# Down projection of the last block: one 512-column product for the high weights in place of two of 256

## The chip, the cores and the metric

The kernel runs on one core of a Trainium2 chip. The metric is the device time of one execution in microseconds (us). Three runs of the kernel before took 3606.94, 3612.01 and 3613.98 us; the median is 3612.01 us.

## The reference

Two transformer blocks follow each other on 256 tokens of width 2048, all in fp32. The second ends in a gated feed-forward layer with a short convolution and then a last norm:

```python
h2 = _modulate(_rmsnorm(x, norm2_w[l]), sh2, s2)
x = x + g2 * _conv_ffn(h2, w_up[l], conv_w[l], conv_b[l], w_down[l])
return _rmsnorm(x, final_w)

def _conv_ffn(h, w_up, conv_w, conv_b, w_down):
    g, u = jnp.split(h @ w_up, 2, axis=-1)
    ...
    return (jax.nn.silu(g) * u) @ w_down        # [256, 5632] @ [5632, 2048]
```

The change is in the last matrix product, `@ w_down`, and in how its result is added to `x` with the gate `g2`.

## The kernel before

Activations lie transposed: features on the 128 partitions, the 256 tokens along the free axis. A product of 128 x 128 weights (loaded into TensorE) with 128 x 256 activations (streamed) gives 128 output features for 256 tokens. `hT` holds the running sum in 16 chunks of that shape.

To keep fp32's precision at the pace of the faster type fp32r, a weight w and an activation h are each cut into a high part, rounded to fp32r, and a low part, what is left. A block of 128 x 128 weights then takes three products into one sum: w_high by h_high, w_high by h_low, w_low by h_high. They are lines 1166 to 1168, in the helper `piece`, which most stages share. Each product has its own weight load, also where two in a row use the same weights.

The down projection has 16 outputs of 128 features; each sums over 5632 = 44 x 128 inputs, so 44 blocks, 704 in all. Weights come in 64 tiles of 11 blocks (704 KB), four tiles for one output, through a ring of four slots; SyncE issues the transfers, each once TensorE has used the tile that lay there. A tile is handled in three pieces of 4, 4 and 3 blocks. For each piece ScalarE copies the weights to fp32r (L605, into `w_parts_ff`, room for eight pieces); VectorE subtracts that from the original, which leaves the low part in the ring (L1712, `ring_low`); TensorE waits for this (`lo_ready`) and multiplies. ScalarE waits for room by `piece_used` or `acc_full`, which the last product of a piece raises. The activations are `hidden`, laid out as 44 chunks of a high and a low half, 256 columns each, next to each other: `hidden_both[:, k, 0, :]` is `HH`, `hidden_both[:, k, 1, :]` is `HL`.

The sums lie in PSUM banks 0 to 3 in turn, in the first 256 of a bank's 512 columns. VectorE evicts one with `down_out` (L2277): gate times sum plus `hT`. In VectorE's order (`down_turn`) the subtractions for tile u + 2 come first; after tile 3, 7, 11 and 15 of a turn follows an eviction. Four outputs are a turn; three turns are one loop on each engine, the fourth is written out, with the squares for the last norm between (`add_squares` L1662 on VectorE, `square` on ScalarE). Behind the last output TensorE sums squares (L1215, L1208), then come mean, root, reciprocal (L1651, L605, L1656) and the scaling of 16 chunks (L2301).

VectorE's own order of writes and reads is kept by `Chain`: `link` counts an instruction's end on a semaphore and waits for it. In a loop `enter` and `leave` tell it how many such counts one turn has.

Products of 512 columns in fp32r exist elsewhere: the second block's input projection has 11 tiles whose activations are 512 tokens wide (context and input together), also by lines 1166 to 1168.

Of the kernel before, what the change touches and what calls it, by code (L numbers as in the profile page):

```python
# [6 lines left out]
ALU = mybir.AluOpType  # L7
# [7 lines left out]
P = 128  # L15
T = 256
# [31 lines left out]
FF = 5632 // P  # L48

RING = 4  # L50
BANKS = 4
# [3 lines left out]
DEEP = 2 * PIECES  # L55
# [20 lines left out]
PB = 4  # L76
# [12 lines left out]
OUTS = {}  # L89
# [10 lines left out]
SPLIT, USED = {}, {}  # L100
# [87 lines left out]
def build_program(nc, A, out):  # L188
    with ExitStack() as ctx:
        def sb(name, shape, dt=F32):  # L190
            return ctx.enter_context(nc.sbuf_tensor(name, shape, dt))

        def sem(name):
            return ctx.enter_context(nc.semaphore(name))

        hT = sb("hT", [P, KC, T])
# [4 lines left out]
        mod2 = sb("mod2", [P, 96])  # L201
# [14 lines left out]
        ring_low = nc.alloc_sbuf_tensor_at("ring_low", [P, RING, D], F32R, offset=nc.lookup_mloc("ring").addr)[:]  # L216

        def split_room(name, kb, *shape):

            return nc.alloc_sbuf_tensor_at(name, [P, *shape], F32R, offset=arena_at + int(kb * 1024))[:]  # L220
        ps = ctx.enter_context(nc.psum_tensor("ps", [P, 8, 512], F32))
# [114 lines left out]
        hidden_both = split_room("hidden", 32, FF, 2, T)  # L336
        HH, HL = hidden_both[:, :, 0, :], hidden_both[:, :, 1, :]
        WF = split_room("w_parts_ff", 120 + APART, DEEP, PB * P)
# [35 lines left out]
        acc_free = sem("acc_free")  # L374
# [80 lines left out]
        lo_ready = sem("lo_ready")  # L455
# [668 lines left out]
        def _(pe):  # L1124
            mm = nc.tensor.matmul
# [12 lines left out]
            def blocks(to, slot, n, moving, at=0):  # L1138

                for k in range(n):  # L1140
                    ins = mm(to, ring[:, slot % RING, (at + k) * P:(at + k + 1) * P], moving(k),  # L1141
                             start=(k == 0), stop=(k == n - 1))
                return ins
# [7 lines left out]
            def tokens_first(slot, b, src, n, tbs, at=0):  # L1151

                for tb in range(tbs):
                    for k in range(n):
                        ins = mm(ps[:, b, tb * P:(tb + 1) * P], src[:, k, tb * P:(tb + 1) * P],
                                 ring[:, slot, (at + k) * P:(at + k + 1) * P], start=(k == 0), stop=(k == n - 1))
                return ins

            def piece(to, parts, m, wait, slot, at, first, n, high, low, k_all):

                pe.wait_ge(lo_ready, wait)
                for b in range(n):
                    k = first + b
                    w_high = parts[:, m, b * P:(b + 1) * P]
                    w_low = ring_low[:, slot, (at + b) * P:(at + b + 1) * P]
                    mm(to, w_high, high(k), start=(k == 0), stop=False)  # L1166
                    mm(to, w_high, low(k), start=False, stop=False)  # L1167
                    ins = mm(to, w_low, high(k), start=False, stop=(k == k_all - 1))  # L1168
                return ins
# [35 lines left out]
            def sum_squares(name, c, ready, sqd, b=4, last=False):  # L1205

                pe.wait_ge(sq_ready, SQUARES[name] + ready)
                ins = mm(ps[:, b, 0:T], ones, sqd[:, c, :], start=(c == 0), stop=(c == KC - 1))  # L1208
                if last:
                    ins.then_inc(sum_ready, 1)  # L1210

            def sum_added(name, sqd, b=4):

                pe.wait_ge(squares_added, SUMS_ADDED[name])
                mm(ps[:, b, 0:T], ones, sqd[:, 0, :], start=True, stop=False)  # L1215
# [38 lines left out]
            for k in range(KC):  # L1254
                pe.wait_ge(x1_ready, k + 1)
                for j in range(PIECES):
                    pe.wait_ge(lo_ready, 16 + SPLIT["qk"] + PIECES * k + j + 1)
                    for t in range(PB):
                        u = PB * j + t
                        to, cols = ps[:, u // 2, (u % 2) * T:(u % 2 + 1) * T], slice(t * P, (t + 1) * P)  # L1260
                        w_high = W1[:, (PIECES * k + j) % DEEP, cols]
                        w_low = ring_low[:, k % RING, u * P:(u + 1) * P]
                        mm(to, w_high, XH1[:, k, :], start=(k == 0 and u % 2 == 0), stop=False, skip_group_check=True)
                        mm(to, w_high, XL1[:, k, :], start=False, stop=False, skip_group_check=True)
                        ins = mm(to, w_low, XH1[:, k, :], start=False, stop=(k == KC - 1), skip_group_check=True)
# [140 lines left out]
            for i in range(NBLK // 2):  # L1406
                for n in range(2 * OHB):
# [4 lines left out]
                    for q in range(OHT):  # L1412
                        ins = mm(ps[:, 4 + j, q * P:(q + 1) * P], oh1[j][:, q, :], oh2[j][:, q, :],
                                 start=True, stop=True)
# [3 lines left out]
            for u in range(16):  # L1418
                bank(OUTS["first"] + u)
                for j in range(PIECES):  # L1420
                    if u == 0:
                        pe.wait_ge(at_ready, PB * (j + 1) + TWO)
                    ins = piece(ps[:, (OUTS["first"] + u) % BANKS, 0:T], WP, (PIECES * u + j) % DEEP,
                                16 + SPLIT["first"] + PIECES * u + j + 1, u % RING, PB * j, PB * j, PB,
                                lambda k: FH[:, k, :], lambda k: FL[:, k, :], KC)
# [83 lines left out]
            for t in range(2):  # L1509
                tile = TILES["ukv"] + t  # L1510
                pe.wait_ge(w_slot[tile % RING], 16 * (tile // RING + 1))
                for n in range(8):
                    o = OUTS["ukv"] + 8 * t + n
                    bank(o)
                    if t == 0:
                        ins = blocks(ps[:, o % BANKS, :], tile, 2, lambda k: ckv[:, k, :], at=2 * n)
                    else:
                        ins = tokens_first(tile % RING, o % BANKS, ckv, 2, 4, at=2 * n)
# [42 lines left out]
            for s in range(32 + 1):  # L1561
# [7 lines left out]
                if s in (19, 21):  # L1569
                    b = (s - 19) // 2  # L1570
# [3 lines left out]
                    for j in range(2):  # L1574
                        ins = mm(ps[:, 1 + 2 * j, :], ones, sq8[:, 4 * b + 2 * j:4 * b + 2 * j + 2, :],
                                 start=True, stop=True)
# [19 lines left out]
                up_tiles(i, 0)  # L1596
            pe.wait_ge(hid_done, 1)

            def down_tiles(i, last=False):

                for n in range(4):
                    pe.wait_ge(acc_free, i * 4 + (OUTS["down"] + n + 1))
                    for p in range(12):
                        blocks_n = PB if p % 3 < 2 else 3
                        ins = piece(ps[:, (OUTS["down"] + n) % BANKS, 0:T], WF, (12 * n + p) % DEEP,
                                    i * 48 + (16 + SPLIT["down"] + 12 * n + p + 1),
                                    p // 3, PB * (p % 3), 11 * (p // 3) + PB * (p % 3), blocks_n,
                                    lambda k: HH[:, k, :], lambda k: HL[:, k, :], FF)
                        ins.then_inc(piece_used if p < 11 else acc_full, 1)
                    if last and n == 3:  # L1610
                        sum_added("f2", X)
                        for c in range(ADDED, KC):
                            sum_squares("f2", c, c - 8, X, last=(c == KC - 1))
# [7 lines left out]
        def _(dve):  # L1621
            ch = Chain(dve, dve_done)
            vv = nc.vector
# [81 lines left out]
            def low(parts, ready, u, slot, n=PIECES * PB, pieces=PIECES):  # L1705

                for j in range(pieces):
                    w = min(PB, n - PB * j) * P
                    m = (pieces * u + j) % DEEP
                    cols = slice(j * PB * P, j * PB * P + w)  # L1710
                    dve.wait_ge(hi_ready, ready + j)
                    vv.tensor_tensor(ring_low[:, slot, cols], ring[:, slot, cols], parts[:, m, 0:w].bitcast(F32),  # L1712
                                     ALU.subtract).then_inc(lo_ready, 1)
# [56 lines left out]
            at = 40  # L1770
# [14 lines left out]
            for j in range(3):  # L1785
                ins = vv.memset(pads[j], 0.0)
# [56 lines left out]
            for t in range(8):  # L1843
                g = ga if t % 2 == 0 else gb
                if t >= 6:
                    low(WO, SPLIT["wo"] + PIECES * (t - 6) + 1, t - 6, t - 6)
                for n in range(4):
                    o, c = OUTS["branch"] + 4 * t + n, 4 * (t // 2) + n
                    dve.wait_ge(acc_full, o + 1)
                    vv.tensor_tensor(g[:, c, :], g[:, c, :], ps[:, o % BANKS, 0:T], ALU.mult).then_inc(acc_free, 1)  # L1850
                if t % 2:
                    c = 4 * (t // 2)
# [26 lines left out]
            for n in range(17):  # L1879
                if n:  # L1880
                    low(WO if n < 15 else WP, SPLIT["wo"] + PIECES * (n + 1) + 1, n + 1, (n + 1) % RING)
                    c, o = n - 1, OUTS["wo"] + n - 1
# [134 lines left out]
            for u in range(1, 17):  # L2017
# [4 lines left out]
                c, o = u - 1, OUTS["first"] + u - 1  # L2022
# [166 lines left out]
            for s in range(32):  # L2189
# [4 lines left out]
                if s in (20, 22):  # L2194
                    b = (s - 20) // 2
# [24 lines left out]
            for n in range(1, 17):  # L2220
                low(WO2 if n < 15 else WF, SPLIT["wo2"] + PIECES * (n + 1) + 1, n + 1, (n + 1) % RING)
                c, o = n - 1, OUTS["wo2"] + n - 1
# [50 lines left out]

            def down_out(i, n):
                dve.wait_ge(acc_full, i * 4 + (OUTS["down"] + n + 1))
                c = i * 4 + n
                vv.scalar_tensor_tensor(hT[:, c, :], ps[:, (OUTS["down"] + n) % BANKS, 0:T],  # L2277
                                        mod2[:, bass.ds(i * 4 + 80 + n, 1)] if not isinstance(i, int) else
                                        mod2[:, 4 * i + 80 + n:4 * i + 81 + n], hT[:, c, :],
                                        ALU.mult, ALU.add).then_inc(acc_free, 1)  # L2280

            def down_turn(i, last=False):
                for u in range(16):
                    if u + 2 < 16 or not last:
                        low(WF, i * 48 + (SPLIT["down"] + 3 * (u + 2) + 1), u + 2, (u + 2) % RING, n=11, pieces=3)
                    if u % 4 == 3:
                        down_out(i, u // 4)
                    if last and u >= 3:
                        c = u - 2
                        add_squares("f2", c, c // 4 + 1 if c < 12 else c - 8, X)  # L2290

            for u in range(2):
                low(WF, SPLIT["down"] + 3 * u + 1, u, u, n=11, pieces=3)
            with dve.Fori(0, 3) as i:
                down_turn(i)
            down_turn(3, last=True)
            dve.wait_ge(acc_free, BANKS + OUTS["end"])
            mean("f2")
# [137 lines left out]
```

## Time and profile before

| | us |
|---|---|
| median of three runs (3606.94 to 3613.98) | 3612.01 |
| span of the profiled execution, first to last instruction | 3609.8 |
| TensorE matmuls busy | 3486.6 (97%) |
| VectorE busy | 2539.8 (70%) |
| ScalarE busy | 1736.5 (48%) |
| mean granted clock of TensorE | 0.990 |

The page gives no whole time for the profiled execution beside its span.

How to read it: PE is TensorE's matmuls, PEld its weight loads, which run beside them; DVE is VectorE, ACT ScalarE, POOL GpSimd. L1166 is line 1166 of the kernel. A group of instructions has its line, engine, operation, output and inputs by name, the tile of the array and the shapes, and the count (x704); behind the bar stand busy us in all and the mean ns of one, and behind the second bar the us for which the engine stood idle just before, with who ended it. The duration of a matmul reaches beyond the start of the next; its end is modelled. In a row of a stretch each engine has its busy us and the number of its instructions (x...) that touch the stretch; the granted clock follows, then the mean busy share of the 16 DMA engines and GB/s. In the chain of waits each piece is shown with start, length and what it was.

### The profile page before, as it was taken

Reading aid. Unit: us, or ns where it says so; the run is one execution under the profiler, and the core shown is the slowest. Engines: PE = TensorE matmul, PEld = TensorE weight load, DVE = VectorE, ACT = ScalarE, POOL = GpSimd, SP = SyncE. Lnnn points to the kernel's source line nnn. Section 1 sums busy time; section 2 is a strip of 40 time slices with the busy share of each in tenths; the row PEclk is TensorE's granted clock in tenths of the full one; section 3 lists DMA queues with packets and bytes.
Section 4 is the critical chain, followed back from the end, with each engine's and each line's share of the span. In section 5 each row is a group of like instructions: output and inputs, shape, how many; then the busy total and the mean of one; then the engine's idle time right before and its main releaser. Section 6 shows DMA issues by size and latency. Waiting matters only on the chain.

```text
span 3609.8 us, 70305 instructions
## 1 busy us (share of the span) xinstructions
PE 3486.6 (97%) x27334; PEld 3340.3 (93%) x27334; DVE 2539.8 (70%) x4334; ACT 1736.5 (48%) x3177; POOL 116.6 (3%) x209
## 2 busy tenths in 40 slices
PE   6899999999999999999999999999998999999998
PEld 5898889998899999999999999888966999999998
DVE  7876535888658797878787888743356677667555
ACT  4541113546855454545545445642255555555444
POOL 0001100000100000000000000000000000000000
PEclk9999999999999999999999999999999999999999
DMA  9979875754666868677877777532211455555554
GB/s 396 394 266 363 341 291 215 272 180 146 221 257 240 310 247 303 256 296 264 301 266 286 281 268 281 188 131 90 94 47 36 160 202 195 189 197 190 178 194 161
DMA packets 118196, 829.40 MB, mean 230 GB/s; under 512 B 13104, under 2 KB 13232, under 8 KB 26800
## 3 DMA queue, kind: packets, MB, share of 16 engines
q1 hardware_dynamic: 88416, 619.20, 47.1%
q0 software_dynamic: 29520, 206.58, 15.2%
q8 instruction: 181, 2.97, 0.3%
q14 instruction: 79, 0.65, 0.0%
HBM read 806.86 MB, written 16.78 MB: 228 GB/s over the span
## 4 chain that ended last, share of the span: by engine, by line
PE 88%; DVE 6%; ACT 2%; DMA 2%; issue 1%; POOL 0%; SPq 0%; DVEq 0%; ACTq 0%
PE ps L1166 23%; PE ps L1168 23%; PE ps L1167 23%; PE ps L1141 9%; PE ps L1244 1%; DVE arena L1722 1%; PE ps L1246 1%; PE ps L1247 1%; ACT arena L605 1%; DVE ring_low L1712 1%; DMA gates_scratch<-arena 1%; DMA ring<-in_w_in 1%; PE ps L1555 1%; PE ps L1193 0%; DMA gates_scratch<-cb 0%
## 5 line engine op out<-in xcount | busy, mean ns | idle before, releaser
L605 ACT ACTIVATE w_parts<-ring 128x512 fp32r<-128x512 f32 x1288 | 795.5, 633 | 920.3 <-PE ps L1168 671.5
L1712 DVE TENSOR_TENSOR ring_low<-ring,w_parts 128x512 fp32r<-128x512 f32 x1288 | 833.9, 690 | 406.8 <-ACT w_parts L605 363.1
L1168 PE MATMUL ps<-x_high,ring_low 128*128 128x256 f32 (+1 forms) x3840 | 1081.9, 282 | 0.0
L1168 PEld LDWEIGHTS ps<-x_high,ring_low 128*128 128x128 f32 x3840 | 721.7, 188 | 7.7
L1166 PE MATMUL ps<-x_high,w_parts 128*128 128x256 f32 (+1 forms) x2464 | 702.7, 285 | 4.5 <-ACT arena L605 3.5
L1167 PE MATMUL ps<-x_low,w_parts 128*128 128x256 f32 (+1 forms) x2464 | 701.4, 285 | 0.0
L1712 DVE TENSOR_TENSOR ring_low<-ring,w_parts_ff 128x512 fp32r<-128x512 f32 (+1 forms) x544 | 356.0, 674 | 202.1 <-ACT w_parts_ff L605 193.9
L1166 PE MATMUL ps<-at_high,w_parts 128*128 128x256 f32 x1792 | 494.6, 276 | 0.0
L1167 PE MATMUL ps<-at_low,w_parts 128*128 128x256 f32 x1792 | 494.6, 276 | 0.0
L1168 PE MATMUL ps<-at_high,ring_low 128*128 128x256 f32 x1792 | 494.6, 276 | 0.0
L605 ACT ACTIVATE w_parts_ff<-ring 128x512 fp32r<-128x512 f32 (+1 forms) x544 | 333.1, 621 | 319.0 <-PE ps L1168 246.2
L1166 PEld LDWEIGHTS ps<-x_high,w_parts 128*128 128x128 f32 x2464 | 463.4, 188 | 12.2 <-ACT arena L605 3.7
L1167 PEld LDWEIGHTS ps<-x_low,w_parts 128*128 128x128 f32 x2464 | 463.3, 188 | 8.2
L1166 PE MATMUL ps<-x_high,w_parts_ff 128*128 128x256 f32 x1376 | 379.8, 276 | 0.0
L1167 PE MATMUL ps<-x_low,w_parts_ff 128*128 128x256 f32 x1376 | 379.8, 276 | 0.0
L1141 PE MATMUL ps<-arena,ring 128*128 128x256 f32 (+1 forms) x1536 | 343.4, 384 | 0.6 <-ACT arena L605 0.6
L1166 PEld LDWEIGHTS ps<-at_high,w_parts 128*128 128x128 f32 x1792 | 336.4, 188 | 0.0
L1167 PEld LDWEIGHTS ps<-at_low,w_parts 128*128 128x128 f32 x1792 | 336.4, 188 | 0.0
L1168 PEld LDWEIGHTS ps<-at_high,ring_low 128*128 128x128 f32 x1792 | 336.4, 188 | 0.0
L1141 PEld LDWEIGHTS ps<-arena,ring 128*128 128x128 f32 x1536 | 290.2, 190 | 47.7 <-issue 9.1
L605 ACT ACTIVATE arena<-ps 128x256 f32<-128x256 f32 (+2 forms) x310 | 133.6, 437 | 325.8 <-PE ps L1141 249.4
L1166 PEld LDWEIGHTS ps<-x_high,w_parts_ff 128*128 128x128 f32 x1376 | 258.3, 188 | 0.0
(283 smaller groups left out, 6307.3 us busy)
## 6 DMA issues: line engine op xcount, KB each, us to landing
ada<-in_ada POOLq DMA_DIRECT2D x144, 1024.0 KB, 6.6
ring<-in_peer_down SPq DMA_DIRECT2D x128, 1024.0 KB, 4.9
ring<-in_peer_up SPq DMA_DIRECT2D x128, 1024.0 KB, 6.3
ring<-in_w_in SPq DMA_DIRECT2D x102, 1024.0 KB, 6.8
ring<-in_w_up SPq DMA_DIRECT2D x88, 1024.0 KB, 4.8
ring<-in_w_down SPq DMA_DIRECT2D x64, 704.0 KB, 4.1
arena<-in_ada SPq DMA_DIRECT2D x32, 1024.0 KB, 8.6
arena<-in_ada POOLq DMA_DIRECT2D x16, 1024.0 KB, 7.9
```

The costliest lines, as they stand in the source:

```text
L605: return nc.scalar.activation(*a, **k)
L1141: ins = mm(to, ring[:, slot % RING, (at + k) * P:(at + k + 1) * P], moving(k), start=(k == 0), stop=(k == n - 1))
L1166: mm(to, w_high, high(k), start=(k == 0), stop=False)
L1167: mm(to, w_high, low(k), start=False, stop=False)
L1168: ins = mm(to, w_low, high(k), start=False, stop=(k == k_all - 1))
L1244: mm(to, high[:, k, tok], w_high, start=(k == 0 and tb % 2 == 0), stop=False, skip_group_check=True)
L1246: mm(to, low[:, k, tok], w_high, start=False, stop=False, skip_group_check=True)
L1247: ins = mm(to, high[:, k, tok], w_low, start=False, stop=(k == KC - 1), skip_group_check=True)
L1555: ins = mm(ps[:, 7, (u % 2) * P:(u % 2 + 1) * P], vv[:, kb, h * P:(h + 1) * P], wt2[u % 2][:, kb * P:(kb + 1) * P], start=(kb == 0), stop= ...
L1712: vv.tensor_tensor(ring_low[:, slot, cols], ring[:, slot, cols], parts[:, m, 0:w].bitcast(F32), ALU.subtract).then_inc(lo_ready, 1)
L1722: vv.tensor_tensor_reduce(ada0[r % 4], ada0[r % 4], cb[:, 0, :], 1.0, 0.0, ALU.mult, ALU.add, mod1[:, 16 * j + k:16 * j + k + 1]).then_inc ...
```

## The change

In the down projection alone `piece` is replaced by `wide_piece`. One product takes the high weights with both halves of `hidden[k]`, 512 columns, into a whole bank; a second takes the low weights with the high half into the bank's first 256 columns. So columns 0 to 255 hold w_high by h_high plus w_low by h_high, and columns 256 to 511 hold w_high by h_low. In the very last block of an output the order is turned, so that the wide product comes last. `down_out` adds the two halves to `hT` one after the other, linked by `Chain`; the bank is freed after the second. The loop on VectorE gets `ch.enter(i, 4)` and `ch.leave(3)` for that.

```diff
+            def wide_piece(bank_of, m, wait, slot, at, first, n):
+
+                pe.wait_ge(lo_ready, wait)
+                for b in range(n):
+                    k = first + b
+                    w_high = WF[:, m, b * P:(b + 1) * P]
+                    w_low = ring_low[:, slot, (at + b) * P:(at + b + 1) * P]
+                    both_parts = hidden_both[:, k, :, :].rearrange("p a b -> p (a b)")
+                    if k < FF - 1:
+                        mm(ps[:, bank_of, :], w_high, both_parts, start=(k == 0), stop=False)
+                        ins = mm(ps[:, bank_of, 0:T], w_low, HH[:, k, :], start=False, stop=False)
+                    else:
+                        mm(ps[:, bank_of, 0:T], w_low, HH[:, k, :], start=False, stop=False)
+                        ins = mm(ps[:, bank_of, :], w_high, both_parts, start=False, stop=True)
+                return ins
...
-                        blocks_n = PB if p % 3 < 2 else 3
-                        ins = piece(ps[:, (OUTS["down"] + n) % BANKS, 0:T], WF, (12 * n + p) % DEEP,
-                                    i * 48 + (16 + SPLIT["down"] + 12 * n + p + 1),
-                                    p // 3, PB * (p % 3), 11 * (p // 3) + PB * (p % 3), blocks_n,
-                                    lambda k: HH[:, k, :], lambda k: HL[:, k, :], FF)
+                        ins = wide_piece((OUTS["down"] + n) % BANKS, (12 * n + p) % DEEP,
+                                         i * 48 + (16 + SPLIT["down"] + 12 * n + p + 1),
+                                         p // 3, PB * (p % 3), 11 * (p // 3) + PB * (p % 3), PB if p % 3 < 2 else 3)
...
-                c = i * 4 + n
-                vv.scalar_tensor_tensor(hT[:, c, :], ps[:, (OUTS["down"] + n) % BANKS, 0:T],
-                                        mod2[:, bass.ds(i * 4 + 80 + n, 1)] if not isinstance(i, int) else
-                                        mod2[:, 4 * i + 80 + n:4 * i + 81 + n], hT[:, c, :],
-                                        ALU.mult, ALU.add).then_inc(acc_free, 1)
+                c, b = i * 4 + n, (OUTS["down"] + n) % BANKS
+                g = mod2[:, bass.ds(i * 4 + 80 + n, 1)] if not isinstance(i, int) else mod2[:, 4 * i + 80 + n:4 * i + 81 + n]
+                ch.link(vv.scalar_tensor_tensor(hT[:, c, :], ps[:, b, 0:T], g, hT[:, c, :], ALU.mult, ALU.add))
+                vv.scalar_tensor_tensor(hT[:, c, :], ps[:, b, T:2 * T], g, hT[:, c, :], ALU.mult, ALU.add)\
+                    .then_inc(acc_free, 1)
...
             with dve.Fori(0, 3) as i:
+                ch.enter(i, 4)
                 down_turn(i)
+            ch.leave(3)
             down_turn(3, last=True)
```

## Rows read from the trace of the kernel before

**Rows 1.** Page, busy time: engine, busy us, share, instructions

```profile
PE 3486.6 (97%) x27334; PEld 3340.3 (93%) x27334; DVE 2539.8 (70%) x4334; ACT 1736.5 (48%) x3177; POOL 116.6 (3%) x209
```

**Rows 2.** Page, the chain that ended last, by engine

```profile
PE 88%; DVE 6%; ACT 2%; DMA 2%; issue 1%; POOL 0%; SPq 0%; DVEq 0%; ACTq 0%
```

**Rows 3.** Groups by line, 3355.06 to 3595: shapes, count, busy us, mean ns, idle

```profile
L1166 PE MATMUL ps<-hidden,w_parts_ff 128*128 128x256 f32 x704 | 194.4, 276 | 2.2 <-DVE ring_low L1712 2.2
L1167 PE MATMUL ps<-hidden,w_parts_ff 128*128 128x256 f32 x704 | 194.3, 276 | 0.0
L1168 PE MATMUL ps<-hidden,ring_low 128*128 128x256 f32 x704 | 194.3, 276 | 0.0
```

**Rows 4.** Four stretches: us; PE, PEld, DVE, ACT, POOL busy; clock; DMA

```profile
3400.00:3580.00 180.00, 180.00 (x1590) 180.00 (x1590) 100.97 (x166) 89.04 (x149) 0.00 (x0) 1.00 0.59 193
3355.06:3594.42 239.36, 239.36 (x2111) 239.36 (x2112) 132.29 (x218) 114.72 (x193) 0.00 (x0) 1.00 0.56 183
2396.00:2411.00 15.00, 15.00 (x135) 15.00 (x134) 9.81 (x17) 8.05 (x15) 0.00 (x0) 1.00 0.61 211
2450.00:2500.00 50.00, 50.00 (x217) 40.47 (x216) 21.11 (x27) 14.28 (x24) 0.00 (x0) 1.00 0.23 84
```

**Rows 5.** Waits, 3355 to 3595: us in total, times, longest us

```profile
DVE ring_low L1712 <- ACT w_parts_ff L605: 97.8, 133, 2.7
ACT w_parts_ff L605 <- DMA ring<-in_w_down: 66.4, 58, 2.7
...
PEld ps L1166 <- DVE ring_low L1712: 2.4, 1, 2.4
PE ps L1166 <- DVE ring_low L1712: 2.2, 1, 2.2
```

**Rows 6.** Groups by line, TensorE, 2450 to 2500: wide products alone

```profile
L1168 PE MATMUL ps<-x_high,ring_low 128*128 128x512 f32 x73 | 29.0, 397 | 0.0
L1166 PE MATMUL ps<-x_high,w_parts 128*128 128x512 f32 x72 | 28.3, 393 | 0.0
L1167 PE MATMUL ps<-x_low,w_parts 128*128 128x512 f32 x72 | 28.2, 392 | 0.0
```

**Rows 7.** Groups by line, 2361.80 to 2361.95: first wide product behind narrow ones

```profile
L1166 PE MATMUL ps<-x_high,w_parts 128*128 128x512 f32 x1 | 0.4, 388 | 0.0
```

**Rows 8.** Groups by line, 2395.20 to 2395.30: first narrow product behind wide ones

```profile
L1168 PE MATMUL ps<-x_high,ring_low 128*128 128x512 f32 x1 | 0.4, 398 | 0.0
L1166 PE MATMUL ps<-x_high,w_parts 128*128 128x256 f32 x1 | 0.3, 281 | 0.0
```

**Rows 9.** Chain in order of time, fp32 products: start us, us, what

```profile
2618.77 5.18 PE ps L1141 x24
2625.66 13.73 PE ps L1141 x32
```

**Rows 10.** Timeline, VectorE, 3369.8 to 3372: start us, us, instruction, idle before

```profile
3370.50 0.48 DVE L2277 SCALAR_TENSOR_TENSOR hT<-ps,mod,hT 128x256 f32 x1
3371.74 0.69 DVE L1712 TENSOR_TENSOR ring_low<-ring,w_parts_ff 128x512 fp32r<-128x512 f32 x1 [0.75 <-ACT w_parts_ff L605]
```

**Rows 11.** Timeline, VectorE: two linked instructions outside a loop

```profile
3353.41 0.29 DVE L2255 CAST hidden<-const 128x256 fp32r<-128x256 f32 x1
3353.74 0.42 DVE L2256 TENSOR_TENSOR hidden<-const,hidden 128x256 fp32r<-128x256 f32 x1
```

**Rows 12.** Chain in order of time, its end

```profile
3594.59 0.13 PE ps L1168
...
3594.81 0.48 DVE hT L2277
3595.29 0.34 DVE arena L1662
...
3595.68 0.70 PE ps L1215 x2
```

## The prediction

> **What bounds the kernel now.** I read the page first. TensorE is busy for 97% of the span [rows 1] and 88% of the chain that ended last is its matmuls [rows 2]. So only a change in the pace of the matmuls, or in what stands before the first or behind the last of a stage, can move the time.
>
> Then the last block's down projection alone. It runs from the first product on `hidden` at 3355.06 us to the start of the last at 3594.42 us: 239.36 us for 704 blocks of three products [rows 3, 4], which is 340.0 ns a block, 113.3 ns a product. The mean of 276 ns that a row shows for one product is not its price, since products overlap: the price is the distance from start to start. Between the two lies a constant, 276 - 113 = 163 ns, with which I read the other rows. TensorE was idle for 2.2 us ahead of the stage and never again in it [rows 3, 5]; the clock was at its upper level, 1.00, throughout [rows 4]. The feeders have room: VectorE is busy for 132 of 239 us and ScalarE for 115 [rows 4]. ScalarE did wait 66 us for weights and VectorE 98 us for ScalarE, but of all that TensorE saw the one 2.2 us [rows 5]. The stage goes at the matmuls' own pace.
>
> **The change on TensorE.** Each block loses one weight load and has two products in place of three: a wide one of 512 columns (high weights against both halves of `hidden`) and a narrow one of 256. The streamed columns stay at 768. It looks like a third fewer instructions, but the mean durations mislead: 276 + 394 against 3 x 276 would promise 158 ns a block, 111 us in all, and that would be wrong, since these durations overlap. What counts is start to start.
>
> The kernel has wide products of the same type already, in the second block's input projection. 217 of them touch a stretch of 50 us [rows 4], 50 / 216 = 231.5 ns each; by their mean duration, (397 + 393 + 392) / 3 - 163 = 231 [rows 6]. Two narrow ones take 226.7, and that holds on the same tiles (15 us with 135 records, touching ends included, so about 134 steps of 112 to 113 ns) [rows 4]. So a wide product is some 5 ns dearer than the two that it replaces, under the same clock of 1.00, though less DMA traffic runs beside it (0.23 against 0.61) [rows 4]. That excess has no cause that I can name from the rows; it is not contention with DMA.
>
> No stretch of the trace alternates wide and narrow, as the new one does. Nearest are the two places where the width changes. The first wide product behind narrow ones has 388 ns, so 225 [rows 7]; the first narrow one behind wide ones has 281, so 118 [rows 8]. Together 343. From the even streams it is 231 + 113.3 = 344.3. The two ways agree to about a nanosecond, so I take 344: 4.0 ns over 340.0, times 704 = +2.8 us. The lowest price that any row supports is 216 for 512 columns' worth of streaming: the fp32 products of 256 columns cost 5.18 / 24 = 0.216 us, those of 512 cost 13.73 / 32 = 0.429, twice that [rows 9], so that type shows a wide product with no excess at all, at two passes. With a narrow one at 113.3 it makes 329.1, so -10.9 x 704 = -7.7 us. The highest is 398 - 163 = 235 for the wide one and 118 for the narrow one [rows 8], 353, so +13 x 704 = +9.2 us.
>
> The Trainium skill ("TensorE: Matmul & The Clock Gate", section Back-to-back issue gap) gives N / 2.4 + 2.5 ns from start to start at the full clock, with weight loads pulled ahead. It would put the wide product at 216 and so speaks against my value. The trace has 231 for this type, so the measurement decides. The same page's section on LDWEIGHTS gives columns / 1.2, 107 ns for one load; beside a narrow product the load side is indeed busy for 180.00 of 180 us, beside wide ones for 40.5 of 50 [rows 4], so by this rule a load removed helps only by the few ns in which it, and not the streaming, sets the narrow pace.
>
> **The change on VectorE.** Each of 16 outputs is evicted by two linked instructions in place of one of 0.48 us [rows 12]. A linked successor outside a loop starts 0.04 us after the end of the first (3353.74 against 3353.41 + 0.29) [rows 11], so the second adds 0.52 us. For 15 outputs it lies beside matmuls: 7.8 us on an engine with 107 us to spare, and behind an eviction the next subtraction stood idle for 0.75 us waiting for ScalarE [rows 10], more than the added piece. Behind the new wait on VectorE's own counter stand the subtractions for the tile three further on (the next two are done), and TensorE waits for these; two tiles of cover are 2 x 11 x 0.340 = 7.5 us, so it costs nothing. If the cover were gone, all of it would show: 7.8 us. The bank is freed one eviction later, but TensorE comes back to it four outputs on, some 60 us. The 16th lies on the path: last product, eviction, sum of squares, then L1215 [rows 12]. +0.5 us; it could be 0.4 or 0.7, no matter for the sum. ScalarE's last square waits for the same eviction and shifts with it.
>
> **What stays.** Weights, their 64 transfers, ScalarE's copies and the semaphores of pieces are the same in number and order; all but the last block of each output end in the narrow product on the low weights, so slots are released at the same points of the sequence. The 2.2 us ahead of the stage is a subtraction's and stays. The extra registers in the loop belong to VectorE, which has room. What is late next is again the matmul.
>
> **The sum.** The profiled execution has a span of 3609.8 us; 3609.8 + 2.8 + 0.5 = 3613.1. The page gives no time of its own for that execution; the median of the runs is 3612.0, 2.2 us above the span, for what lies around it. So 3615.3.
>
> **Rivals.** (a) The excess belongs to wide products that follow wide ones, and alternation clears it: wide 216 as in fp32 [rows 9], narrow 113.3. Faster by 7.7 - 0.5 = 7.2 us: 3604.8. For it: the first wide product behind narrow ones is at 225, below the steady 231 [rows 7, 6]. Against: 225 is not 216, and the narrow one behind a wide one pays 5 ns more, as if the excess was only handed on [rows 8]. It is also where the skill's formula leads. (b) Half of that: wide 225, narrow 113.3, 338.3 a block, -1.2 us and +0.5: 3611.3, no change. For it: rows 7; against: rows 8. (c) The other side: a load of wide weights now has only a narrow product to hide beneath, and each block pays at both ends: wide at its dearest, 235, narrow at 118, 353 a block, +9.2 + 0.5: 3621.7. It becomes a slowdown that can be told from about 349.5 a block. For it: loads are already as busy as the narrow products [rows 4]; against: at the one change to wide the wide product was the cheapest of all [rows 7]. (d) The wide product doesn't come out as one (issued as two halves): 340 a block, only the tail: 3612.5.
>
> **How the numbers follow.** About 0.2% (7.2 us) is what a measurement of this kernel tells from no change. Forecast (342 to 347 a block) 0.50; (b) and its neighbours 0.20; (a) 0.13; (c) 0.12; (d) 0.05. The forecast, (b) and (d) all lie within 0.2%: 0.75. Case (a) ends at that bound and (c) beyond it, and runs of before alone spread over 7 us, so faster 0.11, slower 0.14. The range goes from (a) to (c): 3605 to 3622.
>
> **What would show it.** Right: two groups on `hidden` of 704 each, the wide at a mean near 390 to 394 ns, the narrow at 276 to 281; the stage from first to last product some 242 us; the load side no longer full; two evictions of 0.48 us at the end with L1215 about 0.5 us later behind the last product; TensorE idle in the stage only at its head. Wrong: a wide mean near 379 (216 a product, case a) or near 398 (case c), or new idle time ahead of products that ends in VectorE's subtractions, which would mean that the evictions are not covered.

## The result, and the profile after

Ten runs of each kernel: 3617.90 us after (3612.97 to 3624.96) against 3609.76 us before (3606.25 to 3613.98). The ratio is 1.0025 with a 95% interval of 1.0016 to 1.0033: 6 to 12 us slower. The forecast was 3615.3 us, with a chance of 0.75 for a change within 0.2%. The time lies in the range and the sign is as forecast. The size is not: between the medians it is +8.1 us where +3.3 was forecast, and a block of the stage came out at the price of rival (c), 353 ns. That the time missed by only 2.6 us is in part luck. The forecast stood on a median of three runs, 3612.01 us; over ten runs the median of the kernel before is 2.25 us lower.

The page's line of busy time, in the same columns as [rows 1]:

```profile
PE 3497.6 (97%) x26630; PEld 3321.8 (92%) x26630; DVE 2547.3 (70%) x4350; ACT 1730.9 (48%) x3177; POOL 116.1 (3%) x209
```

704 matmuls and 704 weight loads are gone (26630 against 27334), and TensorE is busy for 11.0 us more. The span of the profiled execution is 3618.7 us, 8.9 us above the 3609.8 of before. Here is where they are, by stretches as in [rows 4] (us; PE, PEld, DVE, ACT, POOL busy; clock; DMA):

```profile
3400.00:3550.00 150.00, 150.00 (x853) 131.24 (x852) 84.56 (x137) 69.93 (x117) 0.00 (x0) 1.00 0.55 186
3354.55:3602.66 248.11, 248.11 (x1408) 217.13 (x1408) 141.03 (x233) 115.20 (x193) 0.00 (x0) 1.00 0.52 177
```

The stage lasts 248.10 us from first to last start, where it was 239.36 [rows 4]: +8.74 us. Its clock is 1.00 and TensorE never stands still in it. The load side was full before; in the 150 us shown it is busy for 131. The remaining 0.2 us of the 8.9 are 0.6 us behind the last product, less 0.5 us by which the stage began earlier. The groups that answer to [rows 3] (shapes, count, busy us, mean ns, idle before):

```profile
L1608 PE MATMUL ps<-hidden,w_parts_ff 128*128 128x512 f32 x688 | 243.4, 397 | 2.2 <-DVE ring_low L1726 2.2
L1609 PE MATMUL ps<-hidden,ring_low 128*128 128x256 f32 x688 | 194.4, 283 | 0.0
...
L1612 PE MATMUL ps<-hidden,w_parts_ff 128*128 128x512 f32 x16 | 6.3, 392 | 0.0
...
L1611 PE MATMUL ps<-hidden,ring_low 128*128 128x256 f32 x16 | 4.4, 278 | 0.0
```

With the constant 163 ns of the prediction, the wide product costs 397 - 163 = 234 ns and the narrow one 283 - 163 = 120: 354, and 248.10 / 704 = 352.4 by the stretch. Forecast were 344. What the places of changing width in the trace of before had shown is there too, but only at the start of an output. TensorE in order of time, second and third block of the stage (start us, us, instruction):

```profile
3355.02 0.39 PE L1608 MATMUL ps<-hidden,w_parts_ff 128*128 128x512 f32 x1
3355.25 0.28 PE L1609 MATMUL ps<-hidden,ring_low 128*128 128x256 f32 x1
3355.37 0.39 PE L1608 MATMUL ps<-hidden,w_parts_ff 128*128 128x512 f32 x1
3355.59 0.28 PE L1609 MATMUL ps<-hidden,ring_low 128*128 128x256 f32 x1
```

Wide 0.22 to 0.23 us, narrow 0.12: less than 0.35 us a block, with the wide durations at 0.39. By the starts in the trace, blocks three to five of each output take 344 to 346 ns in the mean; from the sixth to the 42nd each takes 353.3. And the last blocks of the stage:

```profile
3601.12 0.40 PE L1608 MATMUL ps<-hidden,w_parts_ff 128*128 128x512 f32 x1
3601.36 0.28 PE L1609 MATMUL ps<-hidden,ring_low 128*128 128x256 f32 x1
3601.48 0.40 PE L1608 MATMUL ps<-hidden,w_parts_ff 128*128 128x512 f32 x1
...
3602.54 0.28 PE L1611 MATMUL ps<-hidden,ring_low 128*128 128x256 f32 x1
3602.66 0.40 PE L1612 MATMUL ps<-hidden,w_parts_ff 128*128 128x512 f32 x1
```

From wide to wide 3601.48 - 3601.12 = 0.36 by rounded starts, 0.353 in the mean: the sequence settles at its dearer pace. Taken over the whole stage, the distance from a product's start to the next start is 233.1 ns for the wide product and 119.6 for the narrow one, where each of the three narrow ones of before had 113.4. So some 6 ns of what a block lost stand at the wide product (233.1 against 2 x 113.4) and some 6 at the narrow one. The waits that answer to [rows 5] (us in total, times, longest us):

```profile
DVE ring_low L1726 <- ACT w_parts_ff L605: 97.3, 159, 1.2
...
ACT w_parts_ff L605 <- DMA ring<-in_w_down: 50.5, 57, 1.2
PEld ps L1608 <- DVE ring_low L1726: 2.4, 1, 2.4
PE ps L1608 <- DVE ring_low L1726: 2.2, 1, 2.2
```

TensorE still waits once, 2.2 us, at the head. VectorE's second evictions are hidden; the first of them in order of time, as [rows 10] was:

```profile
3370.55 0.48 DVE L2292 SCALAR_TENSOR_TENSOR hT<-ps,mod,hT 128x256 f32 x1
3371.07 0.48 DVE L2293 SCALAR_TENSOR_TENSOR hT<-ps,mod,hT 128x256 f32 x1
3371.54 0.69 DVE L1726 TENSOR_TENSOR ring_low<-ring,w_parts_ff 128x512 fp32r<-128x512 f32 x1
```

The next subtraction begins 1.0 us after the first eviction where it began 1.24 us after: the addition fell into idle time. The end of the stage in the chain of waits, for [rows 12]:

```profile
3602.82 0.25 PE ps L1612
...
3603.16 0.50 DVE hT L2292
...
3603.68 0.48 DVE hT L2293
3604.16 0.34 DVE arena L1676
...
3604.55 0.70 PE ps L1215 x2
```

From the start of the last product to L1215 it is 3604.55 - 3602.66 = 1.89 us; before it was 3595.68 - 3594.42 = 1.26. Of the 0.63 us the linked eviction is 3603.68 - 3603.16 = 0.52, as forecast, and the wide last product most of the rest.

### The profile page after: what moved, and what is told of

It is laid out like the page before. It is cut to its first block, busy times and chain, and to the rows that moved or that the text cites. A ratio compares the mean times of both kernels' runs of the same rounds, so it can differ in the third digit from the quotient of the medians.

```text
span 3618.7 us, 68925 instructions
## 1 busy us (share of the span) xinstructions
PE 3497.6 (97%) x26630; PEld 3321.8 (92%) x26630; DVE 2547.3 (70%) x4350; ACT 1730.9 (48%) x3177; POOL 116.1 (3%) x209
## 4 chain that ended last, share of the span: by engine, by line
PE 88%; DVE 6%; DMA 3%; ACT 2%; issue 1%; POOL 0%; SPq 0%; DVEq 0%; ACTq 0%
PE ps L1166 20%; PE ps L1167 20%; PE ps L1168 20%; PE ps L1141 9%; PE ps L1608 4%; PE ps L1609 2%; PE ps L1244 1%; DVE arena L1736 1%; PE ps L1246 1%; PE ps L1247 1%; DVE ring_low L1726 1%; ACT arena L605 1%; PE ps L1394 1%; PE ps L1413 1%; DMA gates_scratch<-arena 1%
```

## The experiments

The first theory: the 9 us are the price of the wide product and of the narrow one beside it, 353 ns a block against 340. Its rival: the second sum and the second eviction. After the first run the question was why a wide product is dear: operands' places, alternation of widths, the bank, the weight load, or the streaming itself.

**e1, the wide product cut back into two, both sums and both evictions kept.**

```diff
-mm(ps[:, bank_of, :], w_high, both_parts, ...)
+mm(ps[:, bank_of, 0:T], w_high, HH[:, k, :], start=(k == 0), ...)
+mm(ps[:, bank_of, T:2 * T], w_high, HL[:, k, :], start=False, ...)
 mm(ps[:, bank_of, 0:T], w_low, HH[:, k, :], ...)
```

> The changed kernel with its wide product cut back into two of 256 columns, each half still with its own sum in the bank, and both evictions kept. If the 9 us belong to the wide product and its narrow neighbour (first theory), the stage is back at 340.0 ns a block, 239.4 us, and the kernel stands 0.5 us above the one before: ratio 1.000. If they belong to the second sum and the second eviction (rival), the stage stays near 248 us or TensorE shows idle time, ratio 1.002 or more.

Measured: 3609.5 us against 3607.14, ratio 1.0001 (0.9992 to 1.0011); the stage lasts 239.40 us. Its groups by line:

```profile
L1606 PE MATMUL ps<-hidden,w_parts_ff 128*128 128x256 f32 x704 | 194.4, 276 | 2.2 <-DVE ring_low L1724 2.2
L1607 PE MATMUL ps<-hidden,w_parts_ff 128*128 128x256 f32 x704 | 194.3, 276 | 0.0
L1609 PE MATMUL ps<-hidden,ring_low 128*128 128x256 f32 x704 | 194.3, 276 | 0.0
```

All three are back at 276 ns. The rival falls: the two sums and 16 more evictions cost nothing that can be seen but the 0.5 us of the end (15.9 us from the start of the last product to the end of the span, 15.4 before). The merging into a wide product is the cause, with what it does to the narrow product beside it. The edit also leaves out the turned order of an output's last block, and so do e5, e7, e8 and e12; that is 16 blocks of 704.

**e2 and e3, the high weights at another place.**

```diff
-WF = split_room("w_parts_ff", 120 + APART, DEEP, PB * P)   # 64 bytes
+WF = split_room("w_parts_ff", 120 + 0, DEEP, PB * P)       # e2
+WF = split_room("w_parts_ff", 120 + 0.5, DEEP, PB * P)     # e3
```

> The changed kernel with the high weights of the last block's two feed-forward stages laid 64 bytes lower, so that weights and activations lie at the same phase of their addresses. If the excess of the wide product (233 ns against 216 for the streaming) comes from weight and activation reads meeting in memory, the price of the wide product moves by 5 ns or more, up or down, and the narrow products of the up projection (113.3 ns) may move too. If it doesn't depend on addresses (rival), both stay: 233 and 120 in the down projection, 113.3 in the up projection.

> The same with the high weights 448 bytes higher than in the changed kernel (512 bytes from the even place). Address theory: the wide product's 233 ns moves by 5 ns or more. Rival: 233 and 120 stay, stage 248 us.

Measured: 3635.3 and 3644.2 us in one execution each. The down projection hardly moved: 247.9 and 248.5 us. Its groups in e2:

```profile
L1608 PE MATMUL ps<-hidden,w_parts_ff 128*128 128x512 f32 x688 | 243.1, 397 | 2.2 <-DVE ring_low L1726 2.2
L1609 PE MATMUL ps<-hidden,ring_low 128*128 128x256 f32 x688 | 193.2, 281 | 0.0
```

What moved is the up projection, which holds nothing of this change. 100 us of it, first in the changed kernel, then in e2:

```profile
3100.00:3200.00 100.00, 100.00 (x885) 100.00 (x884) 70.00 (x129) 57.32 (x97) 0.00 (x0) 1.00 0.55 192
```

```profile
3100.00:3200.00 100.00, 100.00 (x851) 100.00 (x850) 67.22 (x122) 55.60 (x93) 0.00 (x0) 1.00 0.53 181
```

885 products against 851 in 100 us: 113.3 ns became 117.8 (e3 the same), and with the 4224 products of that stage that is 19 us; with the 9 of the down projection it is all of the 28 us by which e2 lies above the kernel before, and most of e3's 37. The rest of e3's lies ahead of all that the edit touches: its up projection begins at 2876.4 us, that of e2 at 2867.5 and that of the changed kernel at 2871.7. Such differences from execution to execution are why single executions are compared here by the length of a stage and not by their total. So the price of a narrow product does depend on where weights and activations lie against each other, and the 64 bytes between them are worth 4.5 ns a product; that of the wide product doesn't at these places: it stays at 397 or 398. The address theory was half right, for the wrong product. Both places are a multiple of 512 bytes from the activations' phase, so they are one case rather than two.

**e4, all wide products of a piece first, then the narrow ones.**

```diff
-for b: wide(b); narrow(b)
+for b: wide(b)
+for b: narrow(b)          # the last piece of an output: narrow first
```

> The changed kernel with the products of a piece in another order: its 4 (or 3) wide ones first, then its narrow ones, so that the width changes twice a piece and not twice a block. If the excess is paid at the change of width (118 to 120 ns for a narrow product behind a wide one against 113.3), the stage falls to 231.8 + 113.3 = 345.1 ns a block plus about 7 ns per change, 244.5 us. If every product has its price whatever stands before it (rival: 233 and 120 as now), it stays at 248 us. If wide products in a row get to their steady 231.8 and narrow ones only the first costs 120, 347 ns, 244.5 us: the first theory.

Measured: one execution, 3616.6 us; the stage lasts 245.73 us, 349.0 ns a block.

```profile
L1609 PE MATMUL ps<-hidden,w_parts_ff 128*128 128x512 f32 x704 | 191.6, 394 | 2.2 <-DVE ring_low L1728 2.2
L1613 PE MATMUL ps<-hidden,ring_low 128*128 128x256 f32 x704 | 111.7, 281 | 0.0
```

Wide 394 - 163 = 231, narrow 281 - 163 = 118. 2.4 of 8.7 us come back, less than the 3.6 expected: the wide product has its steady price of before [rows 6], the narrow one keeps most of its surcharge over four in a row. Alternation makes the pair dearer by 3 ns; it isn't the main reason that the pair is dear. Of the other 9 ns above 340.0, about half stand at the wide product (231 against 226.7) and half at the narrow one (118 against 113.3). The first narrow product of a group costs about what those behind it cost (118.4 against 116.4 to 119.4, start to start), so the surcharge isn't paid at the change of width.

**e5, the low weights also against both halves.** Every product is wide; the product of the low parts is added to the result.

```diff
-mm(ps[:, bank_of, 0:T], w_low, HH[:, k, :], ...)
+mm(ps[:, bank_of, :], w_low, both_parts, ...)
```

> The changed kernel with the low weights also against both halves of hidden: two wide products a block, 1024 columns (it adds the product of the two low parts). Theory 1, each wide product has its own price of 231.8 as in the second block's input projection: 463.6 ns a block, stage 326.4 us. Theory 2, it is the alternation of widths that is dear and wide after wide is near 216: 432 ns a block, 304 us.

Measured: stage 325.3 us, 462.1 ns a block, 231.0 a product. Theory 1 of the expectation holds:

```profile
L1606 PE MATMUL ps<-hidden,ring_low 128*128 128x512 f32 x704 | 277.8, 395 | 0.0
L1605 PE MATMUL ps<-hidden,w_parts_ff 128*128 128x512 f32 x704 | 276.0, 392 | 2.2 <-DVE ring_low L1721 2.2
```

**e6, 384 columns in the wide product.**

```diff
-both_parts = hidden_both[:, k, :, :]...              # 512 columns, to ps[:, bank_of, :]
+both_parts = hidden_both[:, k, :, :]...[:, 0:384]    # to ps[:, bank_of, 0:384]
```

> The changed kernel with the wide product cut to 384 columns (the high half of hidden and half of the low one; the rest of that sum is left out). Streaming is 160 ns for 384 columns at the full clock. If the excess comes from the weight load under a product and not from its width, the product costs 160 + 17 to 20 = 177 to 180 ns and the narrow one 120. If it grows with the columns beyond 256, 160 + 10 = 170. If a price of 216 for 512 is lost only by crossing something at the bank's end, 162 to 163.

Measured: stage 207.9 us.

```profile
L1608 PE MATMUL ps<-hidden,w_parts_ff 128*128 128x384 f32 x688 | 204.0, 340 | 2.2 <-DVE ring_low L1726 2.2
L1609 PE MATMUL ps<-hidden,ring_low 128*128 128x256 f32 x688 | 193.3, 281 | 0.0
```

340 - 163 = 177 ns for 384 columns. As an estimate of the streaming alone I take a column a cycle of the 2.4 GHz that a granted clock of 1.00 means: 160 ns for 384 columns and 213 for 512. The measured prices are 17 above the one and 20 above the other. The excess is nearly there at 384 and it isn't something at the bank's end.

**e7, the narrow product's sum in another bank.** It is left out of the result.

```diff
-mm(ps[:, bank_of, 0:T], w_low, HH[:, k, :], ...)
+mm(ps[:, bank_of + 4, 0:T], w_low, HH[:, k, :], start=(k == 0), ...)
```

> The changed kernel with the narrow product's sum in another bank (it isn't added, so the product of the low weights is left out of the result). If wide and narrow hinder each other where they add to the same columns of one bank, the wide one falls towards 216 and the narrow one to 113.3, 329 ns a block, 232 us. If the excess comes from reading operands, both stay at 233 and 120, 248 us.

Measured: stage 248.7 us.

```profile
L1607 PE MATMUL ps<-hidden,w_parts_ff 128*128 128x512 f32 x704 | 248.9, 397 | 2.2 <-DVE ring_low L1722 2.2
L1608 PE MATMUL ps<-hidden,ring_low 128*128 128x256 f32 x704 | 199.2, 283 | 0.0
```

Nothing moved. That both add to the same columns of one bank isn't what makes them dear.

**e8 and e12, weight loads of 32 columns in place of 128.** e8 is the changed kernel, e12 is e1 (narrow products only), each with a quarter of the load.

```diff
-w_high = WF[:, m, b * P:(b + 1) * P]
+w_high = WF[:, m, b * P:b * P + 32]        # w_low alike; outputs to ps[0:32, ...]
```

> The changed kernel with 32 of the 128 weight columns in both products (96 of 128 output features of the down projection are left out). The streamed columns are the same, the load is a quarter. If reads of the next weights take time from the streaming, the wide product falls to 216 to 220 ns and the narrow one to 109 to 111, block 325 to 331, stage 229 to 233 us. If the excess lies in the streaming alone, the wide one stays at 231 to 233 and the narrow one falls only by what its load set, to 115 to 120: 248 us or a little less.

> Narrow products only, as in the run with two sums, but with 32 of the 128 weight columns (96 of 128 output features of the down projection are left out). Streaming 256 columns at 2.4 GHz is 106.7 ns. If the weight load sets the narrow price of 113.3 ns (the load side was busy for 180 of 180 us), the product falls to 107 to 110 ns, stage 226 to 232 us. If reading the streamed operand sets it, it stays at 113 or, by the dearer even stream that wide products show (231.8 / 2), goes to 116: 239 to 245 us.

Measured, e8: stage 245.5 us. Groups by line, then a stretch of 150 us (as above):

```profile
L1607 PE MATMUL ps<-hidden,w_parts_ff 128*32 128x512 f32 x704 | 245.7, 395 | 2.2 <-DVE ring_low L1722 2.2
L1608 PE MATMUL ps<-hidden,ring_low 128*32 128x256 f32 x704 | 195.5, 278 | 0.0
```

```profile
3400.00:3550.00 150.00, 150.00 (x861) 93.01 (x860) 85.22 (x138) 70.32 (x118) 0.00 (x0) 1.00 0.55 188
```

Measured, e12: stage 239.3 us, 339.9 ns a block.

```profile
L1606 PE MATMUL ps<-hidden,w_parts_ff 128*32 128x256 f32 x704 | 194.8, 277 | 2.2 <-DVE ring_low L1724 2.2
```

```profile
3400.00:3550.00 150.00, 150.00 (x1326) 142.82 (x1325) 87.39 (x142) 74.58 (x124) 0.00 (x0) 1.00 0.56 192
```

The loads did get shorter. Their records, in e1 and in e12:

```profile
L1606 PEld LDWEIGHTS ps<-hidden,w_parts_ff 128*128 128x128 f32 x704 | 132.2, 188 | 2.4 <-DVE ring_low L1724 2.4
L1606 PEld LDWEIGHTS ps<-hidden,w_parts_ff 128*32 128x32 f32 x704 | 76.0, 108 | 6.0 <-DVE ring_low L1724 2.4
```

96 columns less are 80 ns less. The records keep 108 ns at 32 columns, so that a load side that is busy in the records for nearly all of the time (142.82 of 150 us in e12) is still no sign of a limit.

In e8 the load side is busy for 93 of 150 us, down from 131 in the same stretch of the changed kernel, and the wide product is at 395 - 163 = 232: the load under it isn't what makes it dear. The narrow one fell from 120 to 116, more than half of its surcharge, and with it the stage by 2.6 us. So beside a wide product the loads do have a share: 3.6 of the 12.4 ns by which a block got dearer. e12 is the sharper one for narrow products alone: with a quarter of the load a narrow product still costs 277 - 163 = 114 (113.3 by the block). There the load doesn't set the price.

**e9 and e10, the activations at another place**, with the high weights moved by as much, so that only the distance to the low weights in the ring changes.

```diff
-hidden_both = split_room("hidden", 32, FF, 2, T);  WF = split_room("w_parts_ff", 120 + APART, ...)
+hidden_both = split_room("hidden", 32 + APART, ...);  WF: 120 + 2 * APART      # e9, 64 bytes up
+hidden_both = split_room("hidden", 32 + APART / 2, ...);  WF: 120 + 1.5 * APART  # e10, 32 bytes up
```

> The changed kernel with hidden 64 bytes higher and the high weights too, so that these two keep their distance and only the distance of hidden to the low weights (in the ring) changes, from an odd to an even number of 64-byte lines. If the wide product's 20 ns above its streaming come from where its operands lie against the weights loaded under it (the ring's), its 233 ns moves by 6 ns or more in either direction. If the place doesn't matter to a wide product, it stays within 3 ns of 233, stage 246 to 250 us.

> The changed kernel with hidden and the high weights 32 bytes higher, so that every operand of the down projection but the low weights starts in the middle of a 64-byte line. If TensorE reads whole 64-byte lines, each product reads one more and costs 6 to 7 ns more: wide 240, narrow 126, stage 258 us. If it reads in steps of 32 bytes or less, 233 and 120 stay, 248 us.

Measured: stage 246.2 us in e9 and 248.1 in e10 (totals 3624.4 and 3644.0 us in one execution each; the up projection, whose weights moved too, went to 115.5 and 117.8 ns a product). The groups of e9, then of e10:

```profile
L1608 PE MATMUL ps<-hidden,w_parts_ff 128*128 128x512 f32 x688 | 241.5, 394 | 2.2 <-DVE ring_low L1726 2.2
L1609 PE MATMUL ps<-hidden,ring_low 128*128 128x256 f32 x688 | 193.3, 281 | 0.0
```

```profile
L1608 PE MATMUL ps<-hidden,w_parts_ff 128*128 128x512 f32 x688 | 243.1, 397 | 2.2 <-DVE ring_low L1726 2.2
L1609 PE MATMUL ps<-hidden,ring_low 128*128 128x256 f32 x688 | 193.3, 281 | 0.0
```

64 bytes up the wide product fell to 394 - 163 = 231 and the pair gained 2.7 ns, under the 6 that would have made the place the cause. 32 bytes up the 6 to 7 ns more a product didn't come. Over all the placements tried the pair lay between 349.7 and 352.9 ns and never near 340.

**e11, the opposite change, on the kernel before.** The wide products that it does have, in the second block's input projection, are cut in two.

```diff
+if high(k).shape[-1] == TA:                       # 512 columns
+    for w, x in ((w_high, high(k)), (w_high, low(k)), (w_low, high(k))):
+        for h in range(2):
+            ins = mm(to[:, h * T:(h + 1) * T], w, x[:, h * T:(h + 1) * T], ...)
+    continue
```

> The opposite change on the kernel before: the 528 products of 512 columns in the second block's input projection are cut into two of 256 each, with twice the weight loads. By the prices of the traces, 231.8 against 2 x 113.3 = 226.7, that saves 528 x 5.1 ns = 2.7 us: the 48 products of one such tile fall from 11.13 to 10.88 us, ratio 0.9993, too little for the clock on the wall to tell. If doubling the loads costs, or two halves of one bank hinder each other, the tile gets longer than 11.13 us.

Measured: 3606.39 us against 3607.45, ratio 0.9991 (0.9982 to 1.0000). The stretch in which [rows 4] counted 217 products in 50 us:

```profile
2450.00:2480.00 30.00, 30.00 (x267) 30.00 (x267) 16.34 (x21) 9.37 (x16) 0.00 (x0) 1.00 0.32 107
```

267 products in 30 us, touching ends included, are 112 to 113 ns each; in the mean over the stretch it is 113.3, 226.7 for what one wide product did in 231.8. Twice the weight loads and the work is done sooner. By the starts in the traces, 144 wide products of the kernel before take 33.15 us from the first to the last and their 288 halves in e11 32.53. 528 x 5.1 ns is 2.7 us, inside the interval measured; the interval's end touches 1, so of the total time alone the gain is not proven. Of the kernels that do the whole work it is the only one whose time lay under that of the one before.

## Why the prediction was right, and where its size was off

- That the stage goes at TensorE's own pace, and so that the change is worth what the products cost from start to start: right. TensorE stood still inside the stage in neither kernel, and 8.74 of the 8.9 us are the stage's length.
- That mean durations mislead: right. They would have promised 111 us; the change lost 9.
- That evictions, the new wait and the second sum are covered but for the last: right, shown by e1 (239.40 us, ratio 1.0001) and by the 0.52 us at the end.
- That the wide product costs more than two narrow ones, against the formula N / 2.4 + 2.5 of the Trainium skill ("TensorE: Matmul & The Clock Gate", Back-to-back issue gap), which gives 216: right, and for this type no run comes near it (231 to 235 in nine kernels). The section calls the formula the gap of an isolated product, with no weight load counted; the prediction had read it as one with loads pulled ahead. Rival (a) falls.
- The failed step is the term of the sum for a block, 344 ns and so +2.8 us. It measured 352.4, +8.7 us. By the prediction's own signs (wide near 398, narrow beyond 281, a stage longer than 242 us) the result was case (c), which had a chance of 0.12: wide 397, narrow 283, 248.1 us. The two estimates for the term agreed within a nanosecond and both were short: one took the first product behind a change of width (225 and 118), the other put together two prices from streams of one width (231 and 113.3). The first misses that the cheap wide product is only the first of a run: the steady pace comes some blocks later, at 353.3. The second misses that a narrow product beside wide ones costs 118 to 120 (e4, e6, after). The right pair was in [rows 8], 235 and 118, and stood in the prediction as the dear end: 353.
- Rival (c) had that number, but its mechanism, a wide load with only a narrow product to hide beneath, is at most a part of it. With a quarter of the load the wide product stays at 232 ns, and the narrow one gives back 3.6 of the 12.4 ns a block (e8). Alternation accounts for some 3 ns (e4); whether these are the same 3 ns no run tells. The other 9 ns are there without alternation: about 4.5 are the wide product's own, which e5 shows without any narrow one (231.0 against 226.7), and about 4.5 are the narrow product's surcharge, which stays in groups of four (e4).
- The prediction took the load to set the narrow pace by a few ns, with the full load side as its sign, beside the Trainium skill's 107 ns a load (same page, LDWEIGHTS). For a stream of narrow products e12 refutes it: 113.3 with a quarter of the load.

Open stays why, with a column a cycle as the estimate of the streaming, fp32r products of 512 columns carry 18 to 20 ns above it and well placed ones of 256 carry 7. For the wide product the bank (e7), the loads (e8), the high weights' place (e2, e3) and the activations' (e9, e10) are each ruled out as the main cause; a common cause in how the streamed operand is read fits e12 and e6, but no run isolated it. Open is also why a narrow product keeps 118 ns in a group of four between wide ones, where it has 113.3 in a stream of its own.

## What to carry to other kernels

Price a product by the distance from one start to the next in a steady stretch, not by its duration and not by the first product behind a change; where a new sequence mixes two kinds, the dear end of what the changes show was the right price here, and the two lower estimates were not. Fewer instructions were not less time, as the streamed columns stayed: here two products of 256 columns beat one of 512 in fp32r, 226.7 against 231 to 235 ns, weight loads included. Before merging products, look for a stage that has the merged form already.

## What the runs showed that was not expected

- A quarter of the weight load left the narrow product at 113.3 ns (e12), though the load side had been busy for all of the time. A full busy count of loads was no sign that they were the limit.
- 64 bytes between the places of weights and activations are worth 4.5 ns in 113.3 to a narrow product (up projection, e2 and e3: 117.8), and nothing to a wide one of the high weights (durations of 397 to 398 ns at all three places). It isn't only the multiple of 512 bytes that is dear: with the up projection's weights 96 bytes from that place a product cost 117.8 ns again (e10), and with 128 bytes 115.5 (e9).
- Against the estimate of a column a cycle, fp32r products of 384 and 512 columns carry 17 and 20 ns more (e6, after), those of 256 columns 7, or 13 beside wide ones.
